# The two branches of a mixture-of-experts loop on TensorE change places in the program

### What does this kernel compute?

```python
def expert_block(args):
    xb, e = args
    h = xb @ w_mlp1[e] + b_mlp1[e]          # (tokens, 1024) @ (1024, 2048)
    glu, lin = jnp.split(h, 2, axis=-1)
    glu = jnp.minimum(glu, SWIGLU_LIMIT)
    lin = jnp.clip(lin, -SWIGLU_LIMIT, SWIGLU_LIMIT)
    a = glu * jax.nn.sigmoid(SWIGLU_ALPHA * glu) * (lin + 1)
    return a @ w_mlp2[e] + b_mlp2[e]        # (tokens, 1024) @ (1024, 1024)
```

### Which lines change?

The comparison is turned round, and with it the order of the two blocks in TensorE's program: the block for two groups now follows the branch directly, and the block for three groups lies behind it. Each block is the same as before, and so is the condition under which it is executed.

```diff
             tokens = pe.value_load(t.lists[0:1, bass.ds(i + 2 * P, 1)], min_val=0, max_val=SEQ)
-            with pe.If(tokens > (NG - 1) * G):
+            with pe.If(tokens < (NG - 1) * G + 1):
+                work(i, NG - 1)
+            with pe.Else():
                 work(i, NG)
-            with pe.Else():
-                work(i, NG - 1)
```

### Where does the old version spend its time?

How to read it: one execution, slowest core, us unless ns; L and a number is a source line. 1 busy time by engine, 2 the same in 40 slices (tenths; PEclk the granted TensorE clock), 3 DMA queues, 4 the chain that set the end, 5 groups by cost and what they waited for, 6 DMA issues and landing times.

```text
span 1515.7 us, 34165 instructions
## 1 busy us (share of the span) xinstructions
PE 1383.8 (91%) x12937; PEld 739.9 (49%) x12938; DVE 708.4 (47%) x1754; ACT 598.0 (39%) x1198; POOL 309.8 (20%) x205
## 2 busy tenths in 40 slices
PE   6999899899998989999999999999999999999882
PEld 4888677566876333444334333343343433434331
DVE  7999996886217423332233223332233322333237
ACT  4544347654325233333333333342333423334323
POOL 2778763412641000000000000000000000000000
PEclk9999999999999999999999999999999999999996
DMA  4222424112248699999999999999999999999996
GB/s 174 97 97 83 126 94 109 38 40 70 98 161 361 251 394 428 428 427 428 428 429 426 418 427 422 423 418 418 427 405 430 419 415 426 411 427 412 427 403 256
DMA packets 52947, 476.38 MB, mean 314 GB/s; under 512 B 10000, under 2 KB 10384, under 8 KB 28272
## 3 DMA queue, kind: packets, MB, share of 16 engines
q1 hardware_dynamic: 43280, 457.55, 73.8%
q0 software_dynamic: 8480, 16.79, 2.9%
q10 hardware_dynamic: 1152, 1.57, 0.4%
HBM read 471.55 MB, written 17.96 MB: 323 GB/s over the span
## 4 chain that ended last, share of the span: by engine, by line
PE 56%; DMA 24%; DVE 9%; issue 6%; ACT 2%; POOL 1%; DVEq 1%; SPq 0%; POOLq 0%; ACTq 0%
PE bank L1173 25%; DMA big<-in_d_w 23%; PE bank L1199 12%; PE bank L566 12%; DVE bank L831 2%; PE bank L1185 1%; DMA y_rows<-mix,sidx 1%; POOL ring_r L296 1%; PE bank L1166 1%; PE bank L670 1%; PE bank L1157 1%; PE bank L683 1%; DVE sm L883 1%; DVE negm L886 1%; PE bank L604 1%
## 5 line engine op out<-in xcount | busy, mean ns | idle before, releaser
L1173 PE MATMUL bank<-big,ring 128*32 128x512 f32 x4992 | 567.9, 600 | 47.2 <-DMA big<-in_d_w 28.4
L1173 PEld LDWEIGHTS bank<-big,ring 128*32 128x32 f32 x4992 | 151.8, 110 | 379.2 <-issue 331.8
L1199 PE MATMUL bank<-big,mix 128*32 128x256 f32 x4992 | 290.2, 382 | 13.7 <-DMA big<-in_d_w 13.7
L1199 PEld LDWEIGHTS bank<-big,mix 128*32 128x32 f32 x4992 | 163.8, 110 | 110.9 <-DMA big<-in_d_w 19.4
L1131 ACT ACTIVATE mix<-bank,sgate 32x256 f32<-32x256 f32 x384 | 178.7, 465 | 66.5 <-PE bank L1199 42.7
L1119 ACT ACTIVATE ring<-ring 128x256 f32<-128x256 f32 x96 | 40.0, 416 | 313.4 <-DVE ring L1332 313.4
L1066 POOL DMA_INDIRECT ring<-u_rows,gidx x34 | 34.4, 1013 | 559.0 <-PE bank L1166 545.4
L1116 ACT ACT_TABLE_LOAD x32 | 41.1, 1283 | 235.1 <-PE bank L1157 235.1
L566 PE MATMUL bank<-mix_r,sm_r 128*128 128x512 f32 x304 | 120.1, 395 | 8.8 <-POOL ring_r L296 8.8
L566 PE MATMUL bank<-mix_r,ring_r 128*128 128x512 f32 x320 | 125.3, 391 | 0.0
L566 PE MATMUL bank<-uT_r,sm_r 128*128 128x512 f32 x304 | 119.0, 391 | 0.0
(11 more groups left out here) (305 smaller groups left out, 1680.6 us busy)
## 6 DMA issues: line engine op xcount, KB each, us to landing
big<-in_d_w SPq DMA_DIRECT2D x192, 2048.0 KB, 21.0
ring<-in_d_dense SPq DMA_DIRECT2D x66, 512.0 KB, 3.2
big<-y_rows SPq DMA_DIRECT2D x2, 2048.0 KB, 21.1
xT<-in_d_xT SPq DMA_DIRECT2D x4, 512.0 KB, 5.7
uT<-in_d_x SPq DMA_DIRECT2D x1, 2048.0 KB, 10.3
u_rows<-xT SPq DMA_DIRECT2D x4, 512.0 KB, 4.2
xT<-y_rows SPq DMA_DIRECT2D x1, 2048.0 KB, 14.4
xT<-y_rows SPq DMA_DIRECT2D x4, 512.0 KB, 5.3
```

Of the source, the lines that this page charges most:

```text
L1173: mm = pe.matmul(halves(bank[g][c * G:(c + 1) * G, :], FC), t.xe[:, k, PLACE[g]:PLACE[g] + G], cols, start=(k == 0), stop=(k == KB - 1), t ...
L1199: mm = pe.matmul(bank[PY[g % 2]][c * G:(c + 1) * G, 0:FC], t.aT[:, g, x, b * G:(b + 1) * G], t.w2[:, b, x, c * FC:(c + 1) * FC], start=(b ...
```

### How long did it take before?

| what | value |
|---|---|
| median of 3 runs | 1520.4 us (1516.9 to 1521.43) |
| profiled execution, its own time | 1517.54 us |
| its span, first to last instruction | 1515.7 us |
| mean granted TensorE clock | 0.978 of full speed |
| TensorE matmuls (PE) busy | 1383.8 us, 91% of the span |
| VectorE / ScalarE / GpSimd busy | 47% / 39% / 20% |
| weight transfers of the experts (`big<-in_d_w`) | 192 of 2048 KB |
| chain that ended last, by line | L1173 25%, transfers `big<-in_d_w` 23%, L1199 12%, L566 12% |

### What was predicted before the run?

The prediction took the DMA engines' weight transfers to bound the loop, with TensorE's shifted idle time absorbed. Nothing removed from the transfers and nothing added summed to 0 us: 1519.5 us, range 1514.5 to 1523.5 us.

### Faster or slower?

Change in run time: +0.30%.

The changed kernel takes 1523.42 us in the median (1522.01 to 1527.47, 16 runs), the kernel before 1519.73 us (1515.34 to 1523.82, 16 runs): a ratio of 1.0030, 95% interval 1.0020 to 1.0039. By the ratio that is about 4.6 us, between the medians 3.7 us: small, but a loss.

What follows compares the result with a forecast made beforehand.

Steps and rivals of the forecast that it cites:

- the idle time ahead of the two blocks changes places: Expert loop, TensorE between experts: 0.37 us saved at each entry into two groups, the same lost at each into three.
- The steady loop absorbs this: Both long stretches: DMA engines busy 1.00 to 1.01, TensorE about 20 us idle, so shifted entries cost 0 us.
- Nothing added, 0 us: Sum over the expert loop: nothing removed from the weight transfers and nothing added, 0 us; within 0.3% given 0.72.
- a small gain likelier than a loss: Whole kernel: the dearer entry moves to where the slack is; faster by over 0.3% 0.18, slower 0.10.
- the full queue of the steady loop: Weight transfers: landing 21.0 us after issue, about 4.9 us each, some four queued; a release 0.37 us off finds it full.
- The strongest slower way that the prediction named: Entries into three groups: thinner queue after the short block delays releases, 14 x 0.37 us, 1525.6 us; slower 0.10.

### Why was the prediction wrong?

**That the idle time ahead of the two blocks changes places, about 0.4 us per entry: right.** Entries into the block of two groups fell from 0.56 to 0.21 us of idle time and those into three rose from 0.19 to 0.61 us. The reading was a little coarse: the 0.56 us belong to an entry behind an expert of three groups, which also leaves its own block by a jump. At 561.15 us of the kernel before, behind an expert of two groups, the same entry shows 0.35 us.

**The steady loop absorbs this: right.** The prediction argued that the weight transfers fill the DMA engines, with some four of them queued at each release. In the profiled pair, from the point where about twelve weight transfers of the loop have been moved (574 us before, 581.5 us after) both kernels take 941.7 us to the end, for the same 390.9 MB. And with about 0.4 us of work added ahead of each block of three groups in the old order, so that 0.61 us lie ahead of each as in the changed kernel, the time from the first issue of a weight transfer to the end was 1014.8 us against 1014.5 us. The new order costs nothing there.

**"Nothing added, 0 us", with a small gain likelier than a loss: wrong, and this is the step that failed.** The prediction took two entries at 800 to 870 us for all entries, and the full queue of the steady loop, read from 540 us on, for the queue at each release. The loop begins at about 495 us. The first expert is different in both respects.

*The main cause.* The first jump over a long block whose code TensorE has not fetched costs it several microseconds, and the change moves this jump from the end of the first expert to its start, where no weight transfer is queued. The first expert has three groups. In the old order its block directly followed the branch (2.32 us of idle time), and the first such jump came at that expert's end, over the block of two groups, 4.51 us ahead of the second expert. In the new order the first expert itself is reached by the jump: 5.56 us, 0.90 us more after six matmul records, and its first matmuls ran at a low clock. The release of the first weight waits for these matmuls, and at that moment the DMA engines have nothing else to move: 4 and 0 GB/s in two windows of the changed kernel, from 504 to 508 and from 508 to 512 us. A delay here goes to the end of the kernel; at the second expert, with transfers in the queue, the delay is hidden in good part.

What shows it:
- With only the first expert's block put in a straight line ahead of the loop, and the new order kept for all others, the kernel took 1514.07 us, 0.18% below the kernel before, where the change had been 0.30% above it. A small part of the gain is that the straight line also needs no register load and no branch there (0.70 us of idle time for 2.32 us).
- With the first expert cut to two groups the sign turns round: 1514.21 us in the old order, 1509.80 us in the new, with 6.46 and 2.37 us of idle time ahead of the first expert.
- With the old order and a block ahead of both that is never executed, the first entry idles 5.63 us where the block is long and 2.13 us where it is four matmuls. So the stall comes with the distance, and neither with a taken branch nor with the swap as such.

*The sum, as it comes out in the profiled pair.* The first release is 511.58 - 501.17 = 10.4 us later. By the timelines that is 0.8 us by which the changed run reached the loop later, 1.7 us that the last small matmuls ahead of the first expert took more at a low clock, 5.56 - 2.32 = 3.2 us and 0.9 us of idle time, and 3.8 us that the first 48 matmul records took more at the low clock. What follows the release is shorter, 1523.2 - 511.58 = 1011.6 us where it was 1515.7 - 501.17 = 1014.5 us; these 2.9 us, all of them before the twelfth transfer has been moved, go with the 4.51 us of idle time ahead of the second expert, now 0.35 us. Together that is +7.5 us, the difference of the spans. Over many runs the loss is 4.6 us by the ratio and 3.7 us between the medians.

Six of the eight other profiles, five of them with the old order, show the same idle time of 3.7 us and the low clock there, so this fall is not of the change's making. Two of the six are of the program of the kernel before: their first release comes at 502.68 and 503.33 us and their spans are 1516.8 and 1517.7 us. Against these the changed kernel releases 8.9 and 8.3 us later and ends 6.4 and 5.5 us later. In the pair with the first expert cut to two groups both runs had the full clock at 488 to 492 us; the first release was 506.76 - 497.45 = 9.3 us later and the span 5.2 us longer where the jump came first.

*The fetch itself.* The instruction queue carries packets of 16 KB (0.36 MB in 22). Around the idle time ahead of the second expert, from 527 to 536 us, it has two in the kernel before. Around the first entry the changed kernel has two from 492 to 505 us; the kernel before has one from 492 to 502 us. With the first expert cut to two groups it has two from 492 to 503 us in the old order, where the first expert is reached by the jump, and none from 490 to 500 us in the new one. From 800 to 1300 us, in the steady loop, there is none in the kernel before and none in the changed one. Code that is met in sequence costs nothing that shows: in the old order with the first expert cut to two groups, the block of three groups, jumped over until then, was first run from 580 to 616 us, with three packets in that time and 0.19 us of idle time ahead of it. The Trainium skill, "Runtime: NRT & Kernel Launch", section "Instruction fetch mechanics", says that instructions come in blocks of 16 KiB through a DMA queue of the sequencer's own, and that a taken branch to a target outside of the two blocks at hand stalls until the target's block has been fetched. By that rule the first entry would stall behind a long block and not behind a short one: the trace agrees, with 5.63 and 2.13 us. The section also says that only two blocks are held and that the store acts as a queue that is refilled in sequence; then each jump in the loop would stall. The trace differs, and decides: both blocks and the loop's end run for 500 us without a packet, with 0.2 to 0.6 us per entry.

The strongest slower way that the prediction named, 14 x 0.37 = 5.2 us through a thinner queue at the entries into the long block, gave nearly the right time by the wrong mechanism: the steady loop took 941.7 us in both.

Not settled is why two kernels of the old order came out at 1.0015, half of the change's ratio: the one with 0.61 us ahead of each block of three groups, and the one with a block of four matmuls, never executed, ahead of the two. In their profiled runs the first release (503.57 and 503.53 us) and the time from there on (1014.8 and 1014.5 us) are those of the unchanged program at the low clock (503.33 and 1014.4 us), so these traces show no loss. How often each kernel meets the low clock ahead of the loop is not known from one profile each.

### What carries over to other kernels?

In a loop with long branches, let the block that the first iteration takes follow the branch directly, or write that iteration out ahead of the loop; as long as the code of all branches stays at hand, the first jump over unfetched code was paid once, wherever it fell, so let it fall where the transfer queue is full. Steady rows say nothing on the first round: read the first iteration's entry by itself, and the DMA's rate beside it. And count the instructions of all branches of a loop together, the ones never taken too.

### What did the runs show of the hardware that was not expected?

- A block that is never executed made the kernel 13.95% slower (1727.31 us): the instruction packets rose from 22 to 156, and 16 us of idle time came back throughout the loop, where an expert of two groups followed one of three, 201.2 us in all from 540 to 1490 us. By the records of one iteration, the block of three groups has about 406 matmuls with as many weight loads, that of two groups 282: with both that is some 1376 instructions, and with a second block of three groups 2188. The Trainium skill, "Runtime: NRT & Kernel Launch", section "Instruction fetch mechanics", gives TensorE's store as 2048 instructions. An estimate from that page puts the first loop inside and the second outside, and the packets agree.
- The stall is not of one size, and it goes with the block jumped over. Over the block of two groups the idle time was 4.51, 4.95, 4.95, 5.27, 5.30 and 5.56 us, over the longer block of three groups 5.63, 6.08, 6.46 and 7.75 us. The clock is lower behind it: where the entry of 6.46 us was met at the full clock, the next 32 matmul records, with a stop of 1.25 us in them, took 8.4 us in place of 3.64 us, at a granted clock of 0.50.
